# One-pass softmax difference, a reordered recurrent part and a paired output projection in a two-block kernel

## The diff under test

- The attention weights are formed up to a factor, as prob0 + (nlam · z0 / z1) · prob1, in one operation on the full tile in place of two. The factor 1/z0 of each row is kept; the head norm takes it into the sums of squares and into the reciprocal root.
- The output projection begins with its first two chunks interleaved: k tiles 0 to 3 of both, then k tiles 4 to 7 of both. The transposes of the head outputs stand between the early k tiles, and use PSUM banks 4 to 7.
- In the recurrent part the softplus of lambda is computed at the start of the program; the second half of each weight split stands ahead of the convolution; VectorE multiplies r by 8·softplus, and Exp and Tanh run on half the tensor at a time in place of single tiles; the split of y is all on VectorE, and one weight split moves behind it.
- At the end of the second MLP the sums of squares move from VectorE to GpSimd, and one weight split stands behind the last squares.
- The output is stored in four pieces in place of one.

```diff
-            sp.wait_ge(out_ready, KT)
-            sp.dma_start(out, y_out[:, :, :]).then_inc(stored, 16)
-            sp.wait_ge(stored, 16)
+            for t in range(0, KT, 2):
+                sp.wait_ge(out_ready, t + 2)
+                sp.dma_start(out[:, t:t + 2, :], y_out[:, t:t + 2, :]).then_inc(stored, 16)
...
+            for j in (1, 2):
+                pool.wait_ge(sq_done, 16 + j + 1)
+                if j == 2:
+                    pool.wait_ge(sq_used, 13)
+                nc.gpsimd.tensor_tensor(acc2[:, :, :], acc2[:, :, :], sq[:, j % 2, :, :], ALU.add).then_inc(sq_used, 1)
+            pool.wait_ge(sq_used, 14)
+            nc.gpsimd.tensor_tensor(acc2[:, 0, :], acc2[:, 0, :], acc2[:, 1, :], ALU.add).then_inc(sq_used, 1)
...
-                            middle=None):
-
-                def part(n, ks):
+                            middle=None, after=None):
...
+                        if after is not None and (c, k) in after:
+                            after[c, k]()
                     return last
                 for c in range(2):
                     start_chunk(n + c, at, free[c])
-                    part(n + c, range(early))
+                    part(n + c, range(early), c)
...
-                        last = nc.tensor.transpose(ps[:, 2 + q - q0, hd * P:(hd + 1) * P], o_n[:, q % 2, hd * P:(hd + 1) * P], ident)
+                        last = nc.tensor.transpose(ps[:, 4 + q - q0, hd * P:(hd + 1) * P], o_n[:, q % 2, hd * P:(hd + 1) * P], ident)
...
                 def finish():
-                    for q in range(len(units) // 4):
-                        outputs(q0 + q)
                     pe.wait_ge(olo_ready, q0 + len(units) // 4)
+
+                def output(q):
+                    return lambda: outputs(q0 + q)
                 pe.wait_ge(o_copied, q0 + len(units) // 4)
-                return finish
+                if len(units) == 8:
+                    return {"middle": finish, "after": {(0, 3): output(0), (1, 0): output(1)}}
+
+                def two():
+                    outputs(q0)
+                    outputs(q0 + 1)
+                return {"middle": finish, "after": {(0, 3): two, (1, 1): output(2), (1, 2): output(3)}}
 
 
...
-                for c in range(4):
-                    n = N_WOUT[l] + c
-                    gemm_f(n, h_hi, h_lo, slice(0, ALLT if l == 0 else SEQ), None, middle=finish if c == 0 else None)
+                width = slice(0, ALLT if l == 0 else SEQ)
+                gemm_f_pair(N_WOUT[l], h_hi, h_lo, width, None, early=KT // 2, **finish)
+                for c in (2, 3):
+                    gemm_f(N_WOUT[l] + c, h_hi, h_lo, width, None)
...
-                act.wait_ge(oss_ready, q0 + nq)
-                A(small[:, S_OSTD:S_OSTD + 4 * nq], small[:, S_OSS:S_OSS + 4 * nq], ACT.Sqrt, bias=sm(S_EPS), scale=1.0 / P)\
+                act.wait_ge(oss_scaled, l + 1)
+                A(small[:, S_ORS:S_ORS + 4 * nq], small[:, S_OSS:S_OSS + 4 * nq], ACT.Sqrt, bias=sm(S_EPS), scale=1.0 / P)\
...
-                        split((0,))
+                        ends = l == 1 and it is None and c == 7
+                        if not ends:
+                            split((0,))
...
+                split_hi(n + 2, parts=(1,))
                 act.wait_ge(psum_free, n + 1)
                 for m in range(2):
                     t = 2 * c + m
                     last = A(xr[:, t, :], od_s[:, m, :], ACT.Identity, scale=V("od_w", 24 + t), bias=V("od_b", t))
                 last.then_inc(xc0, 1)
-                split_hi(n + 2, parts=(1,))
                 act.wait_ge(xc_done, c + 1)
                 A(xr_hi[:, 2 * c:2 * c + 2, :], xr[:, 2 * c:2 * c + 2, :], ACT.Copy).then_inc(xc_hi, 1)
+            A(sm(S_SQRT), sm(S_EPS), ACT.Sigmoid)
             split_hi(N_GATE[0] + 2)
...
-            act.wait_ge(lam_c, 1)
-            act.wait_ge(sig_r, 2)
             for half in range(2):
-                for t in range(4 * half, 4 * half + 4):
-                    A(rg_a[:, t, :], rg_r[:, t, :], ACT.Exp, scale=S2[:, 16 + t:17 + t])
-                    last = A(rg_t[:, t, :], rg_r[:, t, :], ACT.Tanh, scale=S2[:, 8 + t:9 + t])
-                last.then_inc(rg_exp, 1)
+                t = slice(4 * half, 4 * half + 4)
+                act.wait_ge(rg_log, half + 1)
+                A(rg_a[:, t, :], rg_r[:, t, :], ACT.Exp, scale=-1.0)
+                A(rg_t[:, t, :], rg_r[:, t, :], ACT.Tanh).then_inc(rg_exp, 1)
...
-            split_hi(N_GATE[2] + 2, parts=(0,))
-            y_hi(0)
-            split_hi(N_GATE[2] + 2, parts=(1,))
+            split_hi(N_GATE[2] + 2)
             gelu(1, N_GATE[2])
             split_hi(N_GATE[3] + 2, parts=(0,))
             gelu(2, N_GATE[3])
-            y_hi(1)
             split_hi(N_GATE[3] + 2, parts=(1,))
-            y_hi(2)
...
-                    own.step(nc.vector.reciprocal(small[:, S_R:S_R + 2], small[:, S_Z + 2 * (u % 2):S_Z + 2 * (u % 2) + 2]))
+                    z = S_Z + 2 * (u % 2)
+                    own.step(nc.vector.reciprocal(small[:, S_OSTD + i:S_OSTD + i + 17:16], small[:, z:z + 2]))
                     own.join()
-                    own.step(TT(sm(S_R + 1), sm(S_R + 1), sm(S_NLAM + l), ALU.mult))
+                    own.step(STT(sm(S_R), sm(S_ORS + i), sm(S_NLAM + l), sm(z), ALU.mult, ALU.mult))
                     if i >= 2:
                         dve.wait_ge(wgtT_done, u - 1)
-                    own.step(TS(wgt[:, u % 2, 0:w], prob[:, u % 2, 0, 0:w], sm(S_R), None, ALU.mult))
                     own.join()
-                    STT(wgt[:, u % 2, 0:w], prob[:, u % 2, 1, 0:w], sm(S_R + 1), wgt[:, u % 2, 0:w], ALU.mult, ALU.add)\
+                    STT(wgt[:, u % 2, 0:w], prob[:, u % 2, 1, 0:w], sm(S_R), prob[:, u % 2, 0, 0:w], ALU.mult, ALU.add)\
                         .then_inc(wgt_ready, 1)
...
+                inv, sums, rstd = (small[:, b:b + 4 * nq] for b in (S_OSTD, S_OSS, S_ORS))
+                inv2 = S2[:, 24:24 + 4 * nq]
+                own.join()
+                own.step(TT(inv2, inv, inv, ALU.mult))
                 o_sums(q0 + nq - 1)
+                own.join()
+                dve.wait_ge(oss_ready, q0 + nq)
+                TT(sums, sums, inv2, ALU.mult).then_inc(oss_scaled, 1)
                 dve.wait_ge(ostd_ready, l + 1)
-                own.step(nc.vector.reciprocal(small[:, S_ORS:S_ORS + 4 * nq], small[:, S_OSTD:S_OSTD + 4 * nq]))
+                own.step(nc.vector.reciprocal(rstd, rstd))
+                own.join()
+                own.step(TT(rstd, rstd, inv, ALU.mult))
                 own.join()
                 normed(q0)
                 for q in range(nq):
...
                 TT(od_s[:, :, :], ps[:, b:b + 2, 0:SEQ], bc(rbc, 2), ALU.mult).then_inc(psum_free, 1)
+                split_lo(n + 2, parts=(1,))
                 dve.wait_ge(xc0, c + 1)
...
-            def y_lo(i):
+            def y_split(i):
+                t = RG_TILES[i]
+                dve.wait_ge(rg_y, i + 1)
+                CP(xr_hi[:, t, :], rg_r[:, t, :]).then_inc(rg_yhi, 1)
                 dve.wait_ge(rg_yhi, i + 1)
-                t = RG_TILES[i]
                 TT(xr_lo[:, t, :], rg_r[:, t, :], xr_hi[:, t, :].bitcast(F32), ALU.subtract).then_inc(rg_ylo, t.stop - t.start)
...
+            dve.wait_ge(lam_c, 1)
+            for half in range(2):
+                t = slice(4 * half, 4 * half + 4)
+                dve.wait_ge(sig_r, 2 - half)
+                TT(rg_r[:, t, :], rg_r[:, t, :], bcl(S2[:, 8 + 4 * half:12 + 4 * half], SEQ), ALU.mult).then_inc(rg_log, 1)
...
             gated_y(0)
             recurrence_input(1)
+            y_split(0)
             split_lo(N_GATE[2] + 2, parts=(0,))
-            y_lo(0)
             recurrence(1)
             split_lo(N_GATE[2] + 2, parts=(1,))
             copy_gate(3)
             gated_y(1)
             gated_y(2)
-            y_lo(1)
+            y_split(1)
+            y_split(2)
             split_lo(N_GATE[3] + 2, parts=(1,))
-            y_lo(2)
             for c in range(4):
```

More of the change, by code:

```diff
@@ L247, in build_program @@
             sem("pv_done"))
-        o_copied = sem("o_copied")
+        o_copied, oss_scaled = sem("o_copied"), sem("oss_scaled")
         osq_ready, oss_ready, ostd_ready, on_ready, oT_done, ohi_ready, olo_ready = (
@@ L269, in build_program @@
         gg_ready, mean2, rbc_copied = sem("gg_ready"), sem("mean2"), sem("rbc_copied")
-        lam_e, lam_c, sig_r, sig_i, rg_exp, rg_s, rg_sqrt, rg_y, rg_yhi, rg_ylo = (
+        lam_e, lam_c, sig_r, sig_i, rg_exp, rg_s, rg_sqrt, rg_y, rg_yhi, rg_ylo, rg_log = (
             sem("lam_e"), sem("lam_c"), sem("sig_r"), sem("sig_i"), sem("rg_exp"), sem("rg_s"), sem("rg_sqrt"),
-            sem("rg_y"), sem("rg_yhi"), sem("rg_ylo"))
+            sem("rg_y"), sem("rg_yhi"), sem("rg_ylo"), sem("rg_log"))
         out_ready, stored = sem("out_ready"), sem("stored")
@@ L361, in _ @@
                 sp.dma_start(w_raw[:, n % 4, :], w_stream[n]).then_inc(raw_in[n % 4], 16)
```

(59 more changed lines are left out.)

## The computation

```python
def diff_attn(q, k, v, lam):              # layer 0: 256 + 256 keys for x, and 256 keys for ctx
    s = einsum('bhqd,bhkd->bhqk', q, k) * HEAD_DIM ** -0.5
    a = softmax(s, axis=-1).reshape(b, N_HEADS, 2, nq, nk)
    w = a[:, :, 0] - lam * a[:, :, 1]
    return einsum('bhqk,bhkd->bhqd', w, v)
def head_out(o, g_sub, lam_init):         # rms_norm divides by sqrt(mean(o * o) + 1e-6)
    o = rms_norm(o, g_sub) * (1.0 - lam_init)
...
x = x + ga * (concat([pool_mixer(u), head_out(o)]) @ w_out)
...
def odd_mixer(x, w_in, conv_w, conv_b, w_a, b_a, w_x, b_x, lam, w_out):
    gate_branch, xr = split(x @ w_in, 2)
    xr = causal_dwconv(xr, conv_w, conv_b)            # 4 taps
    r = sigmoid(blocks(xr) @ w_a + b_a)               # 4 blocks of 256
    i = sigmoid(blocks(xr) @ w_x + b_x)
    log_a = (-8.0 * r) * softplus(-lam)
    a = exp(log_a)
    u = sqrt(-expm1(2.0 * log_a)) * (i * xr)
    h = associative_scan(lru_combine, (a, u))         # h[t] = a[t] * h[t-1] + u[t]
    return (h * gelu(gate_branch)) @ w_out
```

## Baseline

| what | value |
| --- | --- |
| median of three runs | 1713.98 us |
| the profiled execution: its time, its span | 1715.81 us, 1713.9 us |
| TensorE matmuls busy | 1590.9 us, 93% |
| VectorE busy | 1068.9 us, 62% |
| ScalarE busy | 735.5 us, 43% |
| GpSimd busy | 103.9 us, 6% |
| mean granted TensorE clock | 0.961 |
| attention of layer 0 with 512 keys, VectorE's period for one unit | 2.79 us |
| the same with 256 keys | 1.86 us |
| issue of the output store, end of the span | 1709.66 us, 1713.9 us |

### Profiler output for the unedited kernel

How to read it: one execution, slowest core, us unless ns; L and a number is a source line. 1 busy time by engine, 2 the same in 40 slices (tenths; PEclk the granted TensorE clock), 3 DMA queues, 4 the chain that set the end, 5 groups by cost and what they waited for, 6 DMA issues and landing times.

```text
span 1713.9 us, 27205 instructions
## 1 busy us (share of the span) xinstructions
PE 1590.9 (93%) x11284; PEld 1429.4 (83%) x11284; DVE 1068.9 (62%) x1546; ACT 735.5 (43%) x1044; POOL 103.9 (6%) x97
## 2 busy tenths in 40 slices
PE   4999899999999998979999989669999998899997
PEld 2787576787878787958999978659999988899997
DVE  4644745343343347576666676757877876887875
ACT  3213633223131333164444544326554657664553
POOL 1100000000000000000000020000110200020110
PEclk8999999999999998999999989869999998999999
DMA  9652154334242332224554434204555433454451
GB/s 398 252 221 74 72 198 148 123 119 151 98 148 106 138 147 99 101 89 172 180 193 174 171 113 148 99 1 152 187 181 194 173 129 142 158 187 178 183 184 46
DMA packets 35725, 258.35 MB, mean 151 GB/s; under 512 B 3984, under 2 KB 4000, under 8 KB 4528
## 3 DMA queue, kind: packets, MB, share of 16 engines
q1 hardware_dynamic: 29088, 211.12, 33.9%
q0 software_dynamic: 6544, 45.90, 7.0%
HBM read 255.95 MB, written 1.05 MB: 150 GB/s over the span
## 4 chain that ended last, share of the span: by engine, by line
PE 79%; DVE 14%; ACT 4%; issue 2%; DMA 2%; SPq 0%; DVEq 0%; ACTq 0%
PE ps L467 18%; PE ps L468 17%; PE ps L469 17%; PE ps L487 4%; PE ps L488 4%; PE ps L489 4%; PE ps L554 2%; DVE w_lo L1327 2%; PE ps L538 2%; PE ps L540 2%; PE ps L539 2%; DMA w_raw<-in_w_stream 2%; DVE small L1455 1%; PE ps L575 1%; ACT w_hi L930 1%
## 5 line engine op out<-in xcount | busy, mean ns | idle before, releaser
L930 ACT ACTIVATE w_hi<-w_raw 128x1024 fp32r<-128x1024 f32 x380 | 398.2, 1056 | 609.6 <-PE ps L469 376.4
L1327 DVE TENSOR_TENSOR w_lo<-w_raw,w_hi 128x1024 fp32r<-128x1024 f32 x378 | 466.0, 1237 | 242.1 <-ACT w_hi L930 239.3
L467 PE MATMUL ps<-h_hi,w_hi 128*128 128x256 f32 (+1 forms) x1712 | 542.0, 317 | 21.8 <-DVE h_lo L1576 6.8
L468 PE MATMUL ps<-h_lo,w_hi 128*128 128x256 f32 (+1 forms) x1712 | 534.8, 312 | 0.0
L469 PE MATMUL ps<-h_hi,w_lo 128*128 128x256 f32 (+1 forms) x1712 | 534.3, 312 | 0.0
L467 PEld LDWEIGHTS ps<-h_hi,w_hi 128*128 128x128 f32 x1712 | 331.5, 194 | 51.8 <-issue 16.3
L469 PEld LDWEIGHTS ps<-h_hi,w_lo 128*128 128x128 f32 x1712 | 331.5, 194 | 17.5
L468 PEld LDWEIGHTS ps<-h_lo,w_hi 128*128 128x128 f32 x1712 | 331.6, 194 | 16.5 <-issue 0.4
L487 PE MATMUL ps<-g_hi,w_hi 128*128 128x256 f32 (+1 forms) x448 | 140.4, 313 | 0.0
L488 PE MATMUL ps<-g_lo,w_hi 128*128 128x256 f32 (+1 forms) x448 | 140.4, 313 | 0.0
L489 PE MATMUL ps<-g_hi,w_lo 128*128 128x256 f32 (+1 forms) x448 | 140.4, 313 | 0.0
(11 more groups left out here) (302 smaller groups left out, 2129.3 us busy)
## 6 DMA issues: line engine op xcount, KB each, us to landing
w_raw<-in_w_stream SPq DMA_DIRECT2D x190, 1024.0 KB, 4.8
ada_r<-in_w_ada POOLq DMA_DIRECT2D x20, 1024.0 KB, 5.2
ada_g<-in_w_ada POOLq DMA_DIRECT2D x16, 1024.0 KB, 6.9
ada_r<-in_w_ada SPq DMA_DIRECT2D x4, 1024.0 KB, 14.2
ada_g<-in_w_ada SPq DMA_DIRECT2D x4, 1024.0 KB, 22.6
ada_s<-in_w_ada POOLq DMA_DIRECT2D x4, 1024.0 KB, 5.0
x<-in_x_in SPq DMA_DIRECT2D x2, 1024.0 KB, 7.4
pmat<-in_pool_mats POOLq DMA_DIRECT2D x2, 1024.0 KB, 9.9
```

The lines of the kernel that those rows point to most:

```text
L467: mm(o, wh, hi[:, k, cols], start=(k == 0), stop=False)
L468: mm(o, wh, lo[:, k, cols], start=False, stop=False)
L930: A(w_hi[:, n % 2, k, :].rearrange("p k n -> p (k n)"), w_raw[:, n % 4, k.start * CH:k.stop * CH], ACT.Copy)\
L1327: TT(w_lo[:, n % 2, k, :].rearrange("p k n -> p (k n)"), w_raw[:, n % 4, k.start * CH:k.stop * CH], w_hi[:, n % 2, k, :].rearrange("p k n ...
```

## Expected

The prediction took TensorE, busy 93% of the span, to bound the kernel. Its terms summed as 5 + 5.5 + 1.5 + 5.5 + 2 + 1.5 = 21 us, giving 1693 us, range 1684 to 1702 us.

## Timing with the edit

The kernel now needs 1.2% less time.

The changed kernel takes 1692.34 us (median of four runs, 1686.58 to 1694.70), the kernel before 1713.58 us beside it. The ratio is 0.9877 with a 95% interval from 0.9859 to 0.9894: 21 us faster. The profiled execution took 1694.70 us, with a span of 1692.9 us.

What follows compares the result with a forecast made beforehand.

Steps and rivals of the forecast that it cites:

- TensorE sets the pace: Whole kernel: TensorE is busy 93% of the span, so only its waits and the low clock after them can be won.
- Attention: Attention units: VectorE drops the 0.48 us scaling; 0.2 us for each of 16 wide, 0.26 us for each of 8 narrow, about 5 us.
- First projection: First output projection: k tiles of a second chunk cover the waits; 3.5 us idle and 2.4 us low clock make 5.5 us.
- second 1.5 us: Second output projection: claimed to give 1.5 us.
- Recurrent part: Recurrent part: 5.5 us in all, from the convolution loop, the block matmuls, and whole-half Exp and Tanh.
- the convolution loop: Recurrent part's four convolution steps: stay on VectorE and ScalarE, the next upper half waiting for xr's conversion; 0.5 us a chunk.
- the block matmuls: Recurrent part, at the block matmuls: claimed a gain of 2 us.
- whole-half Exp and Tanh: Recurrent part: 1.5 us net, against two new multiplications and a copy on VectorE.
- the wait for y: Recurrent part: TensorE's 6.9 us wait for y mostly stays.
- Second MLP: End of second MLP: the 4.4 us wait for squares shortens by 2 us, as a weight split and the sums leave VectorE's way.
- Store in four pieces: End of the kernel: saves perhaps 1.5 us of the last 4.2 us.
- The strongest way to be slower: First projection's pair at low clock throughout, about 10 us more, GpSimd and VectorE delays, attention gain hidden: 1719 us; slower 0.02.

Runs made afterwards that it cites:

- the pair alone: Kernel before with only the output projections changed to start with two interleaved chunks, transposes between their k tiles in PSUM banks 4 to 7: 1702.95 us, ratio 0.9958.

## Looking back

### Why the prediction was right as a whole, and wrong in some terms

The main cause of the 21 us: TensorE's idle time went away in two places, and with it some of the time at the low clock. In the first projection 3.7 us of idle time went and 2.4 us of busy time, in the recurrent part 5.0 us and 3.0 us, with the same matmuls. The first two chunks of the output projection cover the transposes: given to the kernel before alone, this took 7.2 us off (ratio 0.9958, 0.9941 to 0.9974), with the two projections 8.3 and 2.1 us shorter in the trace. The recurrent part starts without the softplus ahead of its first step and is otherwise reordered: alone it took 6.8 us off (ratio 0.9960, 0.9946 to 0.9974), 8.0 us in the trace. The one-operation softmax gives 4 to 5 us more over two attentions. The rest is small: 1.1 us at the end, where the store stands, and what the start of the program varies by.

- *TensorE sets the pace, and only its waits and low clock can be won.* Right: its matmuls are 11284 in both, busy for 1590.9 and 1589.7 us, while the span fell by 21.0 us.
- *Attention, 0.2 us per wide (512-key) and 0.26 us per narrow (256-key) unit, 5 us in all.* Right in size: the wide period fell from 2.79 to 2.58 us, the second attention by 2.0 us. In the changed kernel's profile the first attention gained only 0.4 us, as the clock was at 1.2 GHz for its last units; over eight profiles, four with each form, the means differ by 2.8 us, and at nearly the same clock by 2.0 us.
- *First projection 5.5 us, second 1.5 us.* The mechanism was right, the size somewhat low: 6.2 and 1.9 us in the profile, and 8.3 and 2.1 us with the pair alone. Without the middle pauses 3.7 us of idle time go, and the rest is clock, which also varies by 2 us with how the attention before it ends. With one chunk at a time put back in the changed kernel the two projections took 9.7 us more.
- *Recurrent part 5.5 us: 2 us in the convolution loop (0.5 us a chunk), 2 us at the block matmuls, 1.5 us net from whole-half Exp and Tanh; the wait for y mostly stays.* The total was 8.0 us and two of its terms failed. The loop gained 0.4 us: a step went from 7.83 to 7.65 us, since the upper half that VectorE waits for still stands behind the conversion of xr on ScalarE. Exp, Tanh and the split of y gained 0.4 us. The block matmuls gave 2.0 us: from the last xr (the convolved tiles) on, TensorE stood for 3.7 us in place of 4.7 us, and 3.4 us of these matmuls ran at the clock 0.50 in place of 6.2 us. The wait for y stayed (7.5 us in place of 6.9 us). The other 5.2 us came ahead of the first step. What was missed is the softplus: its move got no price, and TensorE's wait in that stretch is only 0.5 us. But its 24 dependent operations took 4.9 us of VectorE ahead of the first step of a loop that VectorE and ScalarE pace, so all of them arrived later, as TensorE's waits between the chunks. With it put back in the changed kernel the first step started 5.0 us later and the stage took 3.4 us more; 1.5 us came back because the low clock then fell on matmuls with a wait behind them.
- *Second MLP 2 us less.* Wrong in sign where it was measured: the last squares came 0.5 us later than before, counted from the first update of x, and the wait of 4.4 us became 4.8 us. Moving the weight split gained 1.1 us, but beside GpSimd's additions a pair of VectorE operations of 0.89 us took 2.74 and 3.71 us. With the sums back on VectorE these were 0.89 us, the squares came 1.7 us sooner and the wait was 3.3 us. At the end of the stage only 0.2 us of that was left. From before to changed the MLP and the even mixer behind it still became 0.6 us shorter together, as TensorE's waits for w_lo, the lower parts of the weights, fell from 5.9 to 4.6 us at one line there.
- *Store in four pieces, 1.5 us.* Right: from the end of the last y_out (1709.63 us before, 1690.21 us after) to the end of the span it took 4.3 us and then 2.7 us; no run had this part by itself. The clock was lower at the broadcast ahead of it (two matmuls took 1.22 in place of 0.70 us), so the end as a whole gained 1.1 us.
- *The strongest way to be slower: the paired chunks of the first projection at the low clock throughout, and the attention gain hidden behind TensorE.* It did not come about: the granted clock was 0.69 from 206 to 212 us and 1.00 from 212 us on. One part of it did, GpSimd's sums delaying their chain.

The sum, 21 us, was met partly by luck, because the underpriced terms (softplus, projections, 1.5 us at the start that the spread of the start can explain) and the overpriced ones (convolution loop, Exp and Tanh, squares, and the first attention of that run) cancel. The changed kernel's own four runs spread over 8.1 us, so a prediction can't be held to less than that.

### What to carry to other kernels

A chain of tiny dependent operations is priced at the engine that runs it, not at the engine that sets the pace: here VectorE leads a loop, and 24 operations of 0.2 us each moved the whole loop by 5 us while TensorE's own wait beside them was 0.5 us. A pause of TensorE can cost more than its length. The low clock followed the pauses in the first projection in all three kernels that had them, and the pause of 1.7 us in the second in one of three, so filling a pause with independent k tiles of the next chunk can be worth more than the wait in the profile. Before work is moved to GpSimd, see which VectorE operations with two SBUF inputs will run beside it: here a pair of them went from 0.89 to 2.74 and 3.71 us.

### What the runs showed of the hardware

- A GpSimd tensor_tensor of 128x1024 (2.4 us) stretched a pair of VectorE scalar_tensor_tensor operations, x and h_hi in SBUF, from 0.89 us to 2.74 and 3.71 us. One by one, each of the three of them that lay beside a GpSimd addition ended 0.28 or 0.29 us behind the end of that addition (at 972.26 us after 971.98 us, 978.79 after 978.50, 980.19 after 979.91), and the fourth, with no addition beside it, took 0.48 us. That fits operations that stood still better than ones that ran slowly. By the Trainium skill, "SBUF — State Buffer", section "SBUF: two separate sides", a VectorE operation with two SBUF inputs and a GpSimd operation that reads SBUF take turns on a shared port pair, and the later one blocks for the whole instruction. The trace agrees, and so does the run with the sums on VectorE, where they took 0.89 us. The convolution loop has the same on a small scale: the w_lo subtraction that began beside GpSimd's xr_lo took 1.54 us, the others 1.21 to 1.23 us.
- The granted clock fell around the end of the first attention in every profile, but not at the same moment: at 199.5 us in the changed kernel, 3.5 us ahead of the attention's last copy, and at 202.1 and 202.4 us in the changed kernel with the softplus back in its old place or the sums of squares back on VectorE, just behind that copy (201.6 us), with the same code there. The attention and the projection together took 3.5 and 3.2 us less there. What decides it was not tested.
